# Prompt attention's masks and value products moved on TensorE, semaphore clears shared out, first weights of three stages loaded one stage earlier

**Profile.** One profiled execution on the slowest core, in us unless ns is written; L12 is line 12 of the kernel. 1 busy time (PEld: TensorE's weight loads), 2 busy tenths in 40 slices (PEclk: granted clock), 3 DMA queues, 4 the chain that ended last, 5 costly groups with the idle time before them and its releaser, 6 DMA issues. The chain is left out here.

```text
span 2608.5 us, 44723 instructions
## 1 busy us (share of the span) xinstructions
PE 2361.5 (91%) x17882; PEld 2062.2 (79%) x17882; DVE 1171.4 (45%) x2127; ACT 796.0 (31%) x1513; POOL 236.0 (9%) x294
## 2 busy tenths in 40 slices
PE   7998759999967769999879999897999998999998
PEld 4555649999944458888748888686999998999998
DVE  3555852555525557777631111223112122555554
ACT  2211242444423334545421110212121112444443
POOL 0002221111012151010000000130000000000000
PEclk9998877999769969999989999898999998999999
DMA  4222312333045420000021221221211112112122
GB/s 171 68 72 80 66 37 84 133 129 132 26 176 219 186 80 2 1 1 1 17 49 25 49 48 25 91 87 53 75 48 40 48 40 84 49 41 81 49 70 76
DMA packets 133725, 183.24 MB, mean 70 GB/s; under 512 B 21952, under 2 KB 111744, under 8 KB 125088
## 3 DMA queue, kind: packets, MB, share of 16 engines
q1 hardware_dynamic: 117776, 91.91, 12.3%
q0 software_dynamic: 13664, 85.46, 8.6%
q10 hardware_dynamic: 2160, 4.14, 0.4%
HBM read 162.46 MB, written 23.16 MB: 71 GB/s over the span
## 5 line engine op out<-in xcount | busy, mean ns | idle before, releaser
L2974 DVE TENSOR_TENSOR f_a_lo<-aT,f_a_hi 128x1088 fp32r<-128x1088 f32 x128 | 164.2, 1290 | 99.9 <-ACT f_a_hi L2936 98.5
L1305 PE MATMUL c_h_ps<-c_xT_hi,c_w_hi 64*128 64x256 f32 (+1 forms) x1152 | 200.1, 313 | 0.9 <-ACT c_xb L1432 0.6
L1305 PE MATMUL c_h_ps<-c_xT_hi,c_w_lo 64*128 64x256 f32 (+1 forms) x1152 | 188.4, 293 | 0.0
L1305 PE MATMUL c_h_ps<-c_xT_lo,c_w_hi 64*128 64x256 f32 (+1 forms) x1152 | 188.1, 293 | 0.0
L2907 PE MATMUL f_ps<-f_a_hi,f_w_hi 128*128 128x384 f32 (+1 forms) x768 | 172.1, 332 | 10.8 <-DVE f_a_lo L2974 10.8
L2751 PE MATMUL e_ps<-e_h_hi,e_w_hi 128*128 128x384 f32 (+1 forms) x768 | 170.0, 329 | 12.2 <-DVE e_h_lo L2798 12.2
L2936 ACT ACTIVATE f_a_hi<-aT 128x1088 fp32r<-128x1088 f32 x128 | 141.9, 1113 | 119.0 <-PE f_ps L2907 118.2
L2788 DVE TENSOR_TENSOR e_w_lo<-aT,e_w_hi 128x1024 fp32r<-128x1024 f32 x32 | 39.2, 1226 | 295.6 <-ACT e_w_hi L2761 295.6
L2907 PE MATMUL f_ps<-f_a_hi,f_w_lo 128*128 128x384 f32 (+1 forms) x768 | 170.2, 329 | 0.0
L2907 PE MATMUL f_ps<-f_a_lo,f_w_hi 128*128 128x384 f32 (+1 forms) x768 | 170.1, 329 | 0.0
L2751 PE MATMUL e_ps<-e_h_lo,e_w_hi 128*128 128x384 f32 (+1 forms) x768 | 169.7, 329 | 0.0
(11 more groups left out here) (476 smaller groups left out, 4945.7 us busy)
## 6 DMA issues: line engine op xcount, KB each, us to landing
aT<-in_w_ffn SPq DMA_DIRECT2D x32, 512.0 KB, 4.0
f_w<-in_w_ffn SPq DMA_DIRECT2D x32, 512.0 KB, 3.5
m_w_g<-in_w_in SPq DMA_DIRECT2D x16, 512.0 KB, 5.2
w_qkv<-in_w_in SPq DMA_DIRECT2D x8, 652.0 KB, 9.9
scratch_x<-o_x POOLq DMA_DIRECT2D x9, 512.0 KB, 4.8
hT<-scratch_x POOLq DMA_DIRECT2D x4, 1152.0 KB, 7.4
scratch_hT_kept<-hT SPq DMA_DIRECT2D x1, 4352.0 KB, 14.4
hT<-scratch_hT_kept SPq DMA_DIRECT2D x1, 4352.0 KB, 14.3
```

Of the source, the lines that this page charges most:

```text
L1305: ins = pe.matmul(h_ps[:, h, 0:n], w1_parts[wp][rows, v, 2 * c + l + CS * half, :], xT[c % RING][xp][rows, l * n + half:l * n + half + n], ...
L2974: dve.tensor_tensor(a_lo[n % AB][:], aT[:, KC * c + k, :], a_hi[n % AB][:].bitcast(F32), ALU.subtract).then_inc(a_split, 1)
```

**Timings so far.**

| | before |
|---|---|
| median of 3 runs (lowest to highest) | 2614.2 us (2609.37 to 2635.19) |
| profiled execution's own time | 2610.06 us |
| its span in the trace | 2608.5 us |
| mean granted TensorE clock | 0.932 |
| TensorE matmul busy | 2361.5 us (91%) |
| TensorE weight load busy | 2062.2 us (79%) |
| VectorE busy | 1171.4 us (45%) |
| ScalarE busy | 796.0 us (31%) |

**Reference program.**

```python
def _layer(x, pos, p, past):
    u, q, kc, vc, ks, vs, kw, vw, g_nsa, g_mix = _project(x, pos, p)
    ...
    o_cmp, p_grp = _cmp_attention(q, kc_all, vc_all, pos, p)
    o_slc = _slc_attention(q, ks_all, vs_all, pos, p_grp)
    g = jax.nn.sigmoid(g_nsa.reshape(B, T, NSA_HEADS, 3))
    o = g[..., 0:1] * o_cmp + g[..., 1:2] * o_slc + g[..., 2:3] * o_win
    nsa_out = o.reshape(B, T, NSA_WIDTH) @ p['nsa_w_up']
    yg = jax.nn.gelu(s5_y)
    s5_out = (yg * jax.nn.sigmoid(yg @ p['s5_w_glu'])) @ p['s5_w_up']
    gate = jax.nn.sigmoid(g_mix)
    merged = gate[..., :D_MODEL] * s5_out + gate[..., D_MODEL:] * nsa_out
    x = x + merged @ p['w_out']
    h = _rmsnorm(x, p['norm_ffn_w'])
    x = x + jnp.square(jax.nn.relu(h @ p['w_ffn1'])) @ p['w_ffn2']
```

**Modification.** Prompt attention: the masks come in as one array with an identity in front, ScalarE rounds it once to the matmul type, and each score tile's mask is added by one more TensorE product (identity times mask) in the same accumulation; VectorE's adds go. The last 128 columns of a score (and the first 128 of a window that has a hidden edge) become products of their own. The value product of selected and window branch is made as two products of 64 stationary columns each, into the two halves of the output's partitions. Semaphores: the clears are dealt out to five engines. Loads: SyncE issues merge's first two sets of weights in glu, the first two of eight chunks of the output projection in merge, and the first FFN weights in the output projection, each into memory of its own.

```diff
@@ Semaphores.__exit__
+                share = lambda n: self.held[n::5]
                 @block.sync
                 def _(sp):
-                    for s in self.held:
+                    for s in share(0):
                         sp.sem_clear(s)
...
+                @block.tensor
+                def _(pe):
+                    for s in share(4):
+                        pe.sem_clear(s)
@@ phase_gemm
                 sp.dma_start(w[k][:], weights(k)).then_inc(w_ld[k], 16)
+            load_ahead(sp)
@@ phase_prompt
                 if br == CMP:
                     s = s_ps[:, 512 * s_at[u]:512 * s_at[u] + NCE]
                     pe.matmul(s, q, c_hi[:, g, :], start=True, stop=False)
-                    ins = pe.matmul(s, q, c_lo[:, g, :], start=False, stop=True)
+                    pe.matmul(s, q, c_lo[:, g, :], start=False, stop=False)
+                    ins = pe.matmul(s, masks[:, 0:P], masks[:, 3 * P + i * NCE:3 * P + (i + 1) * NCE], start=False, stop=True)
                 else:
                     s, k0, n = scores_of(u), tiles[0] * P, len(tiles) * P
-                    for at in range(0, n, 512):
-                        w = min(512, n - at)
+                    edges = {n - P: P, **({0: 2 * P} if br == WIND and i >= WT else {})}
+                    at = 0
+                    while at < n:
+                        w = P if at in edges else min(512 - at % 512, n - P - at)
                         pe.matmul(s[:, at:at + w], q, k_hi[:, g, br - 1, k0 + at:k0 + at + w], start=True, stop=False)
-                        ins = pe.matmul(s[:, at:at + w], q, k_lo[:, g, br - 1, k0 + at:k0 + at + w], start=False, stop=True)
+                        ins = pe.matmul(s[:, at:at + w], q, k_lo[:, g, br - 1, k0 + at:k0 + at + w],
+                                        start=False, stop=at not in edges)
+                        if at in edges:
+                            ins = pe.matmul(s[:, at:at + P], masks[:, 0:P], masks[:, edges[at]:edges[at] + P],
+                                            start=False, stop=True)
+                        at += w
...
+                    pe.nop(nofuse=True)
                     for m, t in enumerate(tiles):
-                        ins = pe.matmul(o_ps[:, g, br, :], pT[u % 2][:, m, :], v_nat[:, t, br, own(g)],
-                                        start=(m == 0), stop=(m == len(tiles) - 1))
+                        for rows in (own(0), own(1)):
+                            ins = pe.matmul(o_ps[rows, g, br, :], pT[u % 2][:, m, rows], v_nat[:, t, br, own(g)],
+                                            start=(m == 0), stop=(m == len(tiles) - 1))
...
+            act.wait_ge(m_ld, 32)
+            copy(masks[:], masks_f[:]).then_inc(masks_set, 1)
...
                 dve.wait_ge(s_done, u + 1)
-                if br == CMP:
-                    link(dve.tensor_tensor(s[:, 0:n], s[:, 0:n], cmp_mask[:, i, :], ALU.add))
-                else:
-                    link.put(dve.tensor_tensor(s[:, n - P:n], s[:, n - P:n], causal[:], ALU.add))
-                    if br == WIND and i >= WT:
-                        link.put(dve.tensor_tensor(s[:, 0:P], s[:, 0:P], behind_win[:], ALU.add))
-                    link.sync()
                 dve.tensor_reduce(nmax[:, u:u + 1], s[:, 0:n], X, ALU.max, negate=True).then_inc(max_set, 1)
@@ phase_merge
-            load(0, 0)
-            load(0, 1)
             with sp.Fori(1, DT // 2) as i:
                 for k in range(2):
                     sp.wait_ge(multiplied, 2 * NC * i + NC * k - NC)
-                    load(i, k)
+                    load_merge_weights(sp, d, w, w_ld, i, k)
+            load_ahead(sp)
@@ phase_out
+                if isinstance(t, int) and t == 0:
+                    load_out_weights(sp, d, w, w_ld, range(n_first, DT))
                 if isinstance(t, int) and t == TT:
                     sp.dma_start(xt[k][0:NS, :], d["x_sample"].rearrange("b t n -> (b t) n")).then_inc(x_ld[k], 16)
                 else:
                     sp.dma_start(xt[k][:], tile(x_p, t)).then_inc(x_ld[k], 16)
-                if isinstance(t, int) and t == 0:
-                    wo = d["w_out"].rearrange("z (c p) n -> p (z c) n", p=P)
-                    for c in range(DT):
-                        sp.dma_start(w[:, c, :], wo[:, c, :]).then_inc(w_ld[c], 16)
             token_tiles(sp, load)
+            load_ahead(sp)
@@ build
+                phase_gemm(nc, "glu", columns("s5_w_glu"), 1, FT, yT,
...
+                           ahead_of_merge)
+                phase_merge(nc, d, r, mergedT, hT_at, yT_at, merge_w, merge_w_at, merge_ld,
+                            lambda sp: load_out_weights(sp, d, lambda c: out_w[:, c, :], out_ld, range(len(out_ld))))
+            phase_out(nc, d, r, mergedT, hT, oT_at, mt_at, out_w, out_w_at, out_ld,
+                      lambda sp: load_ffn1_weights(sp, d, ffn1_raw[:], 0).then_inc(ffn1_ld, 16))
```

More of the change, by code:

```diff
@@ L92, in __exit__, with _ @@
             with self.nc.Block() as block:
+                share = lambda n: self.held[n::5]
                 @block.sync
                 def _(sp):
-                    for s in self.held:
+                    for s in share(0):
                         sp.sem_clear(s)
+                @block.scalar
+                def _(act):
+                    for s in share(1):
+                        act.sem_clear(s)
+                @block.vector
+                def _(dve):
+                    for s in share(2):
+                        dve.sem_clear(s)
+                @block.gpsimd
+                def _(pool):
+                    for s in share(3):
+                        pool.sem_clear(s)
+                @block.tensor
+                def _(pe):
+                    for s in share(4):
+                        pe.sem_clear(s)
         self.stack.close()
@@ L440, with phase_gemm @@
 assert sum(n for _, n in CHUNKS) == TOK
-def phase_gemm(nc, name, weights, n_pairs, kt, src, act_step, dve_step=None):
+def phase_gemm(nc, name, weights, n_pairs, kt, src, act_step, dve_step, load_ahead):
     with ExitStack() as ctx:
@@ L2103, in phase_prompt @@
         ident, qkT, v_nat, gates, kc_p, vc_p, oT, oTs = (r[n] for n in ("ident", "qkT", "v_nat", "gates", "kc_p", "vc_p", "oT", "oTs"))
-        causal = sb("causal", [P, P])
-        behind_win = sb("behind_win", [P, P])
-        cmp_mask = sb("cmp_mask", [P, TT, NC_P])
+        masks_f = sb("masks_f", [P, 3 * P + TT * NCE])
+        masks = sb("masks", [P, 3 * P + TT * NCE], F32R)
         any_cmp = sb("any_cmp", [P, 1])
@@ L2137, in _ @@
         def _(sp):
-            for dst, name in ((causal, "causal"), (behind_win, "behind_win"), (any_cmp, "any_cmp")):
-                sp.dma_start(dst[:], d[name]).then_inc(m_ld, 16)
-            sp.dma_start(cmp_mask[:], d["cmp_mask"]).then_inc(m_ld, 16)
+            sp.dma_start(masks_f[:], d["prompt_masks"]).then_inc(m_ld, 16)
+            sp.dma_start(any_cmp[:], d["any_cmp"]).then_inc(m_ld, 16)
+            sp.wait_ge(m_ld, 32)
             sp.dma_start(r["hT"][:, :, 0:TOK], d["hT_kept"]).then_inc(h_ld, 16)
@@ L2254, in features @@
                     ins.then_inc(pt_done, 1)
+            pe.wait_ge(masks_set, 1)
             for v in starts[0]:
@@ L2328, in _ @@
                                       ALU.subtract).then_inc(lo_set, 1)
-            dve.wait_ge(m_ld, 64)
+            dve.wait_ge(m_ld, 32)
             def maximum(u):
@@ L2383, in _, with load_merge_weights, load_out_weights, phase_merge @@
             take_features(dve, copy, NG - 1, 0)
-def phase_merge(nc, d, r, mergedT, hT_at, free_at):
-    parts = (("g1", "hT", DT), ("g2", "hT", DT), ("s5", "yT", FT), ("nsa", "oT", NG))
+MERGE_PARTS = (("g1", "hT", DT), ("g2", "hT", DT), ("s5", "yT", FT), ("nsa", "oT", NG))
+def load_merge_weights(sp, d, w, w_ld, i, k):
+    ft = 2 * i + k
+    rows = lambda name: d[name].rearrange("z k n -> (z k) n")
+    for g in range(2):
+        at = OFF_MIX + D * g
+        sp.dma_start(w[k][g][:], rows("w_in")[:, ds(at + ft * P, P)].rearrange("(c p) n -> p c n", p=P)).then_inc(w_ld[k], 16)
+    sp.dma_start(w[k][2][:], rows("s5_w_up")[:, ds(ft * P, P)].rearrange("(c p) n -> p c n", p=P)).then_inc(w_ld[k], 16)
+    for g in range(NKV):
+        sp.dma_start(w[k][3][g * DH:(g + 1) * DH, :, :],
+                     rows("nsa_w_up")[g * NG * DH:(g + 1) * NG * DH, ds(ft * P, P)].rearrange("(j q) n -> q j n", q=DH)
+                     ).then_inc(w_ld[k], 16)
+def load_out_weights(sp, d, w, w_ld, chunks):
+    wo = d["w_out"].rearrange("z (c p) n -> p (z c) n", p=P)
+    for c in chunks:
+        sp.dma_start(w(c), wo[:, c, :]).then_inc(w_ld[c], 16)
+def phase_merge(nc, d, r, mergedT, hT_at, free_at, w, w_at, w_ld, load_ahead):
+    parts = MERGE_PARTS
     with ExitStack() as ctx:
@@ L2394, in phase_merge @@
         over = lambda name, shape, at: nc.alloc_sbuf_tensor_at("m_" + name, shape, F32R, offset=at)
[L2395 to L2399, removed]
```

(73 more changed lines are left out.)

**Outcome.** New time over old: 0.9842, so faster.

| | before | after |
|---|---|---|
| median (lowest to highest, 4 runs each) | 2616.58 us (2609.37 to 2635.19) | 2577.84 us (2564.76 to 2587.86) |
| ratio, 95% interval | 1 | 0.9842 (0.9809 to 0.9874) |
| span of the profiled execution | 2608.5 us | 2581.8 us |
| mean granted TensorE clock | 0.932 | 0.933 |
| TensorE matmul busy | 2361.5 us | 2378.5 us |

The change makes the kernel 1.6% faster; by the ratio that is 41 us of 2616.58.

The account below looks back on a forecast made before the run. The prediction took TensorE to bound prompt attention, busy for all but some 30 us. Its terms, 30 - 30 - 8 - 18 - 3 - 6 = -35 us, gave 2579 us, range 2535 to 2610.

Parts of the forecast that it names:

- Early loads: Gaps before merge, output projection and first FFN product: 18.4, 12.1 and 12.2 us to about 10, 6 and 8, -18 us.
- A clock that falls less in the shorter gaps: Gaps before merge, output projection and first FFN product: being shorter, they let TensorE's clock fall less, -3 us.
- Value products: Prompt attention: split value products hold 148 us; two column groups save 20%, half of four groups' 40%, -30 us.
- Masks on TensorE: Prompt attention: 224 more products at 0.12 us cost about +27 us; VectorE's adds leaving bring little.
- shorter pieces: Prompt attention: score products cut into shorter pieces cost TensorE some +3 us.
- Prompt attention as a whole: Prompt attention: added and saved TensorE work nearly even, so about -8 us for the stage.
- the waiting given back: Prompt attention: shorter VectorE chains give back most of the 10.5 us before the first value products, -8 us.
- Clears: Nine stage ends: semaphore clears on five engines instead of one, by estimate -6 us.
- The way to slower: Prompt attention: half-width products don't overlap, each as long as a full one, +143 us, about 2752 us; slower by over 1%: 0.08.

**Why the prediction was right, and where a term was off.**

The forecast was 2579 us, from 2614.2 us less 35; measured were 2577.84 us. The measured gain, 41 us by the ratio 0.9842 (33 to 50 by its interval), has two causes of about the same size, and in both TensorE's waiting goes. Loading the first weights of merge, output projection and first FFN product one stage earlier, alone, gives ratio 0.9942, 15 us: TensorE's waits in front of these stages fall from 18.4, 12.1 and 12.2 us to 9.9, 8.1 and 7.2. The changed prompt attention alone gives 0.9937, 16 us: TensorE's idle time in it falls from 23.0 to 6.3 us at a busy time that is nearly the same (327.14 and 331.27 us), since the value products as two halves save about what the masks on TensorE cost. The half-width value products alone, with the masks left to VectorE, give 11 us of these 16. The clears alone give 0.9980, 5 us, an interval that reaches 1.0001. The three make 36 to 37 us; the rest lies within the intervals.

That 2579 lies so close to 2577.84 is in part luck: prompt attention gave 8 us more than forecast, and loads, clock and clears together some 7 us less.

- **Early loads, forecast -18 us.** Right. The three longest waits fell by 19.0 us in the changed kernel; the loads alone gave 15 us (ratio 0.9942, interval 0.9924 to 0.9961). The forecast gaps of 10, 6 and 8 us came as 9.8, 7.9 and 6.0: merge's as forecast, the other two the other way round. For the output projection only two of eight chunks are early, and VectorE splits the other six after their load.
- **A clock that falls less in the shorter gaps, forecast -3 us.** No gain of this kind is seen; the term stood on no row. The mean granted clock did rise in the stretch with glu (0.80 to 0.86) and in that with the output projection (0.91 to 0.94), but TensorE's busy time in them did not fall (31.45 to 32.40 and 112.09 to 112.21 us). From VectorE's first split of merge's weights to merge's end both profiled executions took 317.8 us.
- **Value products, forecast -30 us.** The mechanism, overlap of products in different column halves, was right; the size was not. The forecast took for two column groups half of what four had shown, 20%; two gave 36%, since sixteen halves last 0.69 us where eight full ones lasted 1.08, and the group's own time fell by 53 us (148.0 to 95.0). But with the half-width products alone TensorE's busy time in the stage fell only by 21.2 us (327.14 to 305.91). Part of the group's time was overlap with its neighbours, and the forecast had no price for the change of width: a half-width product starts 0.20 us behind a full-width one, another full-width one 0.11 us behind. That the gain of these products is overlap is shown by the order: with all lower halves first and all upper halves behind them the same 2112 products hold TensorE for 132.0 us, and the kernel's ratio goes from 0.9842 to 0.9978. The Trainium skill, page "TensorEngine Tiling (Array Packing)", Tiling Modes, Key Properties, says that different tiles can load weights and multiply in parallel; the trace agrees, 95.0 us against 132.0 us for the same products in another order. The Trainium skill, page "TensorEngine Tiling (Array Packing)", Theoretical Speedup, puts the limit at 2x for a dimension of up to 64; here it is 1.56x by the group's busy time (148.0 over 95.0).
- **Masks on TensorE, forecast +27 us and +3 us for shorter pieces.** Somewhat large as TensorE work: with the masks alone its busy time in the stage grew by 20 us, at a clock of 0.95 against 0.92. What was mis-stated is what VectorE's adds had cost. The forecast said that VectorE was not what TensorE mostly waited for. But with the masks moved to TensorE, and nothing else changed, TensorE's idle time in the stage fell from 23.0 to 6.1 us. More TensorE work alone might have hidden waits; but with the half-width products as well the idle time was 6.3 us, at a busy time within 4.1 us of before. So most of this waiting hung on the adds in the kernel before already. The masks alone still gave nothing (median 2617.2 us against 2613.07), as their products take what the waits give. The half-width products alone gave 11 us and left TensorE idle for 34.0 us; both together gave 16 us. Whether the masks are worth the 5 us between is not settled, since the intervals overlap (7 to 15 and 10 to 22 us).
- **Prompt attention as a whole, forecast -8 us.** The term that was mis-sized is the waiting given back: forecast were 8 us, out of the 10.5 us in front of the first value products (that wait fell to 2.2 us), and TensorE's idle time in the stage fell by 16.7 us. The other terms, 30 us less and 30 us more TensorE work, were both too large (21.2 and 20 us measured, each alone) and still cancelled: with both the busy time moved by 4.1 us. The stage gave 16 us (interval 10 to 22).
- **Clears, forecast -6 us.** 5 us measured, with an interval from 10 us to none: it fits, and is not settled. No row stood behind the 6 us either.
- **The way to slower, half-width products that don't overlap and cost as much as full ones (2752 us).** It did not come. Without alternation sixteen half-width products last 0.97 us where eight full ones lasted 1.08, so one costs about half of a full one, and that kernel took 2612.05 us.

**What to carry to other kernels.**

When a product's moving side is short, cut its stationary side into column halves and issue the halves alternately into the two halves of the output's partitions: the order carries the gain (sixteen take 0.62 us to the next product when they alternate and 0.90 when they don't, eight full ones 0.92). Count the change of width at each end of such a group, here some 0.1 us. Judge the step by TensorE's busy and idle time over the whole stage and not by the group's own time: here the group lost 53 us, the stage's busy time 21.2 us, and 11.0 of these came back as waiting. Before TensorE is made shorter in a stage where it is almost always busy, look therefore for the chain that stands just behind it. At a stage's start, load early only what its first product waits for, into memory of its own, and look whether the wait's end moves from a DMA to the end of the stage in front.

**What the runs showed of the hardware that was not expected.**

In the changed kernel's profiled execution TensorE's granted clock fell from full (2.4 GHz) to half (1.2 GHz) in the midst of prompt attention, with TensorE busy. Windows of that stretch:

```profile
1150.00:1195.00 45.00, 44.74 (x591) 41.07 (x591) 29.13 (x68) 23.78 (x68) 0.00 (x0) 1.00 0.01 2
1195.00:1199.00 4.00, 4.00 (x28) 3.48 (x28) 1.22 (x4) 2.42 (x10) 0.00 (x0) 0.75 0.01 4
1199.00:1235.00 36.00, 36.00 (x236) 32.27 (x237) 16.17 (x44) 12.71 (x41) 0.00 (x0) 0.51 0.00 1
1235.00:1240.00 5.00, 5.00 (x61) 4.44 (x60) 3.31 (x9) 1.59 (x4) 0.00 (x0) 1.00 0.00 0
```

TensorE had been busy for 44.74 of the 45 us before, stayed busy throughout, and yet ran about 36 us at half clock: 6.6 matmuls in a microsecond (236 in 36) where there had been 13.1 (591 in 45). The Trainium skill, page "TensorE: Matmul & The Clock Gate", Part 1, lists the 1.2 GHz state as that of an idle or cold array; here only 0.26 us of idle time stand in the 45 us ahead of the fall and none in it, and the measurement decides. It isn't the only such fall: with prompt attention changed alone the granted clock was 0.50 from 1038 to 1057 us, TensorE busy for all 19 us, and for 46.50 of the 47 us from 990 to 1037. In the kernel before, shorter falls stood behind longer waits: 0.50 from 1051 to 1057 us, behind 10 us in which TensorE was busy for 7.22. What brought about the falls with TensorE busy was not tried. It matters for reading: in the pair of profiled executions prompt attention gained only 4.4 us, and with the same instructions the profiled execution of prompt attention alone, with the shorter fall, was 8.2 us shorter than that of the changed kernel (337.59 against 345.76).
